# Token mixers: key columns share a slab with A values, scores and values swap banks, selection split in two, masks ahead of outputs, a new order of TensorE's steps

## The diff under test

- The index key's 72 columns and the values of A (256 columns) form slab 1, the values of C slab 4, the values of B alone slab 7. The values of A are read out of the bank in a step of their own.
- Scores of all maps lie in banks 6 and 7, the products with the values in banks 2 and 3; the branch projections swap their bank pairs.
- `select` takes a range of rounds: the second tile's first five rounds stand before the fifth rotation, the other three behind the mask of the second map. The mask of the first map stands before the sixth rotation.
- VectorE places the mask of the next map ahead of the output (`finish`) of this one.
- ScalarE's exponentials are a step `exp` of their own, and `ORDER` is redone.

```diff
-HEADS_QI, HEADS_KI, VALUES_AB, VALUES_C, GATE0 = 0, 1, 4, 7, 8
+HEADS_QI, HEADS_KI, VALUES_C, VALUES_B, GATE0 = 0, 1, 4, 7, 8
-IN_COLS = [[(QI, W)], [(KI, HD + IDX_HEADS)], [(QA, W)], [(QB, W)], [(VA, W // 2), (VB, W // 2)], [(Q1, W)], [(K1, W)], [(VC, W)]]
+KI_W = HD + IDX_HEADS
+IN_COLS = [[(QI, W)], [(KI, KI_W), (VA, W // 2)], [(QA, W)], [(QB, W)], [(VC, W)], [(Q1, W)], [(K1, W)], [(VB, W // 2)]]
@@ _order()
-    quarters(0, 10)
+    quarters(0, 9)
     step(("roots", 1), ("turn", 0))
+    quarters(9, 10)
+    step(("turn", 1))
     quarters(10, 11)
-    step(("turn", 1))
-    quarters(11, 12)
-    step(("scores", 0))
-    quarters(12, 13)
+    step(("values_a",), ("scores", 0))
+    quarters(11, 13)
+    step(("scores", 1))
+    quarters(13, 14)
     step(("roots", 2))
-    quarters(13, 14)
-    step(("scores", 1))
     quarters(14, 15)
-    step(("turn", 2))
-    quarters(15, 16)
-    step(("scores", 2))
-    quarters(16, 17)
+    step(("turn", 2), ("scores", 2))
+    quarters(15, 17)
+    step(("scores", 3))
+    quarters(17, 18)
     step(("roots", 3))
-    quarters(17, 18)
-    step(("scores", 3))
     quarters(18, 20)
     step(("turn", 3))
-    quarters(20, 25)
-    step(("roots", 4))
-    quarters(25, 27)
-    step(("turn", 4))
-    quarters(27, 29)
+    quarters(20, 26)
+    step(("roots", 4), ("scores", 4))
+    quarters(26, 28)
+    step(("turn", 4), ("exp", 4), ("scores", 5))
+    quarters(28, 30)
     step(("roots", 5), ("lambda",))
-    quarters(29, 31)
+    quarters(30, 33)
     step(("turn", 5))
-    quarters(31, 33)
-    step(("scores", 4))
     quarters(33, 34)
-    step(("probs", 4), ("scores", 5), ("values", 4))
-    quarters(34, 36)
-    step(("probs", 5), ("scores", 6), ("values", 5))
-    quarters(36, 38)
-    step(("probs", 6), ("scores", 7), ("values", 6))
-    quarters(38, 40)
-    step(("probs", 7), ("scores", 8), ("values", 7))
+    step(("probs", 4), ("exp", 5), ("scores", 6))
+    quarters(34, 35)
+    step(("values", 4), ("probs", 5))
+    quarters(35, 36)
+    step(("exp", 6), ("values", 5))
+    quarters(36, 37)
+    step(("probs", 6), ("scores", 7))
+    quarters(37, 38)
+    step(("exp", 7), ("values", 6))
+    quarters(38, 39)
+    step(("probs", 7), ("scores", 8))
+    quarters(39, 40)
+    step(("exp", 8), ("values", 7))
     quarters(40, 41)
     step(("scores", 9))
-    quarters(41, 43)
-    step(("probs", 9), ("scores", 10), ("values", 9))
-    quarters(43, 44)
+    quarters(41, 42)
+    step(("exp", 9))
+    quarters(42, 44)
+    step(("probs", 9), ("scores", 10))
+    quarters(44, 45)
+    step(("exp", 10), ("values", 9))
+    quarters(45, 46)
     step(("scores", 11))
-    quarters(44, 47)
+    quarters(46, 47)
+    step(("exp", 11))
+    quarters(47, 49)
     step(("probs", 11))
-    quarters(47, 48)
+    quarters(49, 50)
     step(("values", 11))
-    quarters(48, 52)
+    quarters(50, 54)
     step(("heads",))
-    quarters(52, 56)
+    quarters(54, 56)
@@ TensorE
-        def score_bank(m):
-            return 6 if m < NIDX else 2
+        SCORE, VALUE = 6, 2
+        SELECT_EARLY = 5
...
-                    if m == NIDX:
-                        pe.wait_ge(in_evac, EVACS * L + evacuated(VALUES_C + 1))
-                    elif m > NIDX:
+                    if m > NIDX:
...
+                    if u == 0:
+                        pe.wait_ge(qkT_act, NGROUPS * NT * (L + 1))
...
-                    if u >= 2:
+                    if u == 0:
+                        pe.wait_ge(in_evac, EVACS * L + evacuated(VALUES_B + 1))
+                    elif u >= 2:
                         pe.wait_ge(o_ready, UNITS * L + u - 1)
...
-                            mm = nc.tensor.matmul(bank[6 + u % 2][:, dv * h:dv * h + dv], probT[u][:, b, h, :],
+                            mm = nc.tensor.matmul(bank[VALUE + u % 2][:, dv * h:dv * h + dv], probT[u][:, b, h, :],
...
-                            mm = parts(bank[2 * (r % 2) + t][:, :], n, o_hi[:, k, P * t:P * t + P], o_lo[:, k, P * t:P * t + P],
+                            mm = parts(bank[2 * (1 - r % 2) + t][:, :], n, o_hi[:, k, P * t:P * t + P], o_lo[:, k, P * t:P * t + P],
@@ ScalarE
+                def values_a():
+
+                    for t in range(NT):
+                        act.wait_ge(heads_read, NGROUPS * NT * L + NT * GROUP_AT[HEADS_KI] + t + 1)
+                        nc.scalar.activation(qkv[:, t, VA:VA + W // 2], bank[IN_BANK[HEADS_KI] + t][:, KI_W:KI_W + W // 2],
+                                             ACT.Copy, scale=rstd[:, t:t + 1]).then_inc(in_evac, 1)
...
                         mm.then_inc(relu_done, 1)
-                        return
+
+                def exp(m):
+
+                    nk = P * (MAPS[m][1] + 1)
                     act.wait_ge(masked, SOFT * L + m - NIDX + 1)
@@ VectorE
-                def select(t):
+                def select(t, first, end):
+
                     nk = P * (t + 1)
-                    v.tensor_tensor(left[t][:, 0:nk], score[t][:, 0:nk], causal[:, t, 0:nk], ALU.add)
-                    dve.drain()
-                    for _ in range(TOPK // 8):
+                    if first == 0:
+                        v.tensor_tensor(left[t][:, 0:nk], score[t][:, 0:nk], causal[:, t, 0:nk], ALU.add)
+                        dve.drain()
+                    for _ in range(first, end):
                         v.max(m8[:, :], left[t][:, 0:nk])
                         dve.drain()
                         v.match_replace(left[t][:, 0:nk], m8[:, :], left[t][:, 0:nk], TAKEN)
                         dve.drain()
-
-                    v.tensor_scalar(picked[t][:, 0:nk], left[t][:, 0:nk], 2 * NEG, NEG, ALU.is_gt, ALU.mult)
-                    dve.drain()
-                    v.tensor_tensor(picked[t][:, 0:nk], picked[t][:, 0:nk], causal[:, t, 0:nk], ALU.add)
-                    dve.drain()
+                    if end == TOPK // 8:
+
+                        v.tensor_scalar(picked[t][:, 0:nk], left[t][:, 0:nk], 2 * NEG, NEG, ALU.is_gt, ALU.mult)
+                        dve.drain()
+                        v.tensor_tensor(picked[t][:, 0:nk], picked[t][:, 0:nk], causal[:, t, 0:nk], ALU.add)
+                        dve.drain()
 
...
                 rotate(0)
                 rotate(1)
+                index_sum(0)
                 rotate(2)
-                index_sum(0)
                 index_sum(1)
+                index_sum(2)
                 rotate(3)
-                index_sum(2)
-                select(0)
+                select(0, 0, TOPK // 8)
                 index_sum(3)
+                select(1, 0, SELECT_EARLY)
                 rotate(4)
+                mask(NIDX)
                 rotate(5)
-                select(1)
-                mask(NIDX)
...
                     if m in UNIT_OF:
                         probabilities_out(m)
-
-                        finish(m)
                     if m + 1 < len(MAPS):
                         dve.drain()
-                        if MAPS[m + 1][0] == "C1" and MAPS[m][0] == "B":
-
-                            dve.wait_ge(lexp_ready, L + 1)
-                            v.tensor_tensor(nlam[:, :], lexp[:, 1:2], lexp[:, 0:1], ALU.subtract)
-                            dve.drain()
-                            v.tensor_tensor(nlam[:, :], nlam[:, :], lamc[:, bass.ds(L, 1), 0:1].rearrange("q a b -> q (a b)"), ALU.subtract)
-                            v.tensor_tensor(subln[:, :], subln[:, :], lamc[:, bass.ds(L, 1), 1:2].rearrange("q a b -> q (a b)").broadcast_to([P, CV]), ALU.mult)
-                            dve.drain()
                         mask(m + 1)
+                    if m == NIDX:
+                        select(1, SELECT_EARLY, TOPK // 8)
+                    if m in UNIT_OF:
+
+                        finish(m)
+                        dve.drain()
+                    if kind == "B" and t == NT - 1:
+
+                        dve.wait_ge(lexp_ready, L + 1)
+                        v.tensor_tensor(nlam[:, :], lexp[:, 1:2], lexp[:, 0:1], ALU.subtract)
+                        dve.drain()
+                        v.tensor_tensor(nlam[:, :], nlam[:, :], lamc[:, bass.ds(L, 1), 0:1].rearrange("q a b -> q (a b)"), ALU.subtract)
+                        v.tensor_tensor(subln[:, :], subln[:, :], lamc[:, bass.ds(L, 1), 1:2].rearrange("q a b -> q (a b)").broadcast_to([P, CV]), ALU.mult)
+                        dve.drain()
```

More of the change, by code:

```diff
@@ L109 @@
 NROOTS = NGROUPS - 1
-EVACS = 2 * (IN_SLABS - NGROUPS)
+EVACS = 2 * (IN_SLABS - NGROUPS + 1)
 def evacuated(s):
-    return 2 * sum(1 for i in range(s) if i not in GROUP_AT)
+    return 2 * sum(1 for i in range(s) if i not in GROUP_AT or i == HEADS_KI)
 NSUM = 33
@@ L728, in quarter @@
                                 pe.wait_ge(heads_read, NGROUPS * NT * L + NT * GROUP_AT[before] + t + 1)
-                            else:
+                            if before == HEADS_KI or before is not None and before not in GROUP_AT:
                                 pe.wait_ge(in_evac, EVACS * L + evacuated(before) + t + 1)
```

(39 more changed lines are left out.)

## The program it belongs to

```python
def mixer_sublayer(x, ...):
    hn = rms_norm(x, norm_g)
    proj = hn @ w_in                                  # 1024 x 6728
    (qa, ka, va, qb, kb, vb, qi, ki, wi, q1, q2, k1, k2, vc, ga, gb, gc) = jnp.split(proj, ...)
    # A: causal attention, 4 heads of 64 (256 tokens are one block)
    o_a = moba_attention(norm_rope(qa), norm_rope(ka), va)
    # B: causal attention over the 64 keys that the indexer (8 heads) picks for each query
    logits = einsum(rope(qi), rope(rms_norm(ki))) * 64 ** -0.5
    score = einsum(wi, relu(logits));  _, sel = lax.top_k(score, 64)
    o_b = dsa_attention(norm_rope(qb), norm_rope(kb), vb, sel)
    # C: (softmax(q1 k1) - lam * softmax(q2 k2)) @ vc, 4 heads of 128, then an RMS norm per head
    o_c = rms_norm(diff_attention(q1, q2, k1, k2, vc, lam)) * (1 - lam_init)
    merged = sigmoid(ga) * (o_a @ w_proj_a) + sigmoid(gb) * (o_b @ w_proj_b) + sigmoid(gc) * (o_c @ w_proj_c)
    return x + merged @ w_out
# then x = x + hier_moe(rms_norm(x)): top group of 4, top 2 of its 8 experts, SwiGLU, 32 experts' weights
```

## Baseline

| what | value |
|---|---|
| median of three runs | 1477.34 us (1473.49 to 1478.3) |
| the profiled execution's own time | 1476.32 us |
| its span in the trace | 1474.5 us |
| TensorE matmuls busy | 1372.8 us (93%) |
| VectorE / ScalarE / GpSimd busy | 430.0 / 412.4 / 337.3 us |
| DMA | 479.75 MB, mean 325 GB/s |
| chain that ended last | PE 68%; DMA 17%; DVE 6%; ACT 4%; issue 3% |

### One profiled run, no edit

One profiled execution on the slowest core, in us unless ns is written; L12 is line 12 of the kernel. 1 busy time (PEld: TensorE's weight loads), 2 busy tenths in 40 slices (PEclk: granted clock), 3 DMA queues, 4 the chain that ended last, 5 costly groups with the idle time before them and its releaser, 6 DMA issues.

```text
span 1474.5 us, 18333 instructions
## 1 busy us (share of the span) xinstructions
PE 1372.8 (93%) x6608; PEld 793.0 (54%) x6608; DVE 430.0 (29%) x1090; ACT 412.4 (28%) x672; POOL 337.3 (23%) x152
## 2 busy tenths in 40 slices
PE   6999999899999999999978988998999999999997
PEld 5777777644444444433466876885444444444433
DVE  4455343421211211211155544344121121121111
ACT  3545464411111111111154555542111111111111
POOL 3675558300000000000046654781000000000000
PEclk9898999999999999999979999999999999999999
DMA  5435338879999999999933443496999999999995
GB/s 188 168 132 211 115 115 318 366 304 426 427 428 427 427 429 427 427 428 428 394 127 118 169 172 114 177 376 246 422 427 427 429 428 426 427 427 428 427 429 233
DMA packets 73358, 479.75 MB, mean 325 GB/s; under 512 B 11952, under 2 KB 17072, under 8 KB 48432
## 3 DMA queue, kind: packets, MB, share of 16 engines
q1 hardware_dynamic: 72544, 477.86, 79.0%
q10 hardware_dynamic: 720, 0.63, 0.2%
HBM read 477.42 MB, written 1.05 MB: 325 GB/s over the span
## 4 chain that ended last, share of the span: by engine, by line
PE 68%; DMA 17%; DVE 6%; ACT 4%; issue 3%; DVEq 2%; SPq 0%; ACTq 0%
PE bank L959 22%; DMA ring<-w_e_up 16%; PE bank L1000 13%; PE bank L708 7%; PE bank L710 7%; PE bank L709 7%; PE bank L1014 4%; PE bank L927 2%; PE bank L812 1%; ACT qkv L1173 1%; DVE y_lo L1686 1%; PE bank L980 1%; DMA ring<-w_in 1%; PE bank L781 1%; ACT y_hi L1246 1%
## 5 line engine op out<-in xcount | busy, mean ns | idle before, releaser
L1261 POOL TENSOR_TENSOR w_lo<-ring,w_hi 128x1024 fp32r<-128x1024 f32 (+1 forms) x144 | 327.7, 2298 | 653.8 <-ACT w_hi L1078 653.4
L959 PE MATMUL bank<-ring,units 128*64 128x512 f32 x2048 | 458.4, 600 | 19.3 <-DMA ring<-w_e_up 16.0
L959 PEld LDWEIGHTS bank<-ring,units 128*64 128x64 f32 x2048 | 146.5, 138 | 282.0 <-issue 270.6
L1000 PE MATMUL bank<-ring,qkv 128*64 128x512 f32 x1024 | 226.8, 594 | 4.1
L708 PE MATMUL bank<-w_hi,h_hi 128*128 128x512 f32 (+1 forms) x448 | 184.2, 411 | 1.9 <-ACT gates L1134 1.9
L709 PE MATMUL bank<-w_lo,h_hi 128*128 128x512 f32 (+1 forms) x448 | 178.8, 399 | 0.0
L710 PE MATMUL bank<-w_hi,h_lo 128*128 128x512 f32 (+1 forms) x448 | 178.5, 399 | 0.0
L1078 ACT ACTIVATE w_hi<-ring 128x1024 fp32r<-128x1024 f32 (+1 forms) x144 | 143.6, 1013 | 77.6 <-PE bank L710 65.6
L1000 PEld LDWEIGHTS bank<-ring,qkv 128*64 128x64 f32 x1024 | 84.7, 137 | 125.6 <-issue 124.9
L1238 ACT ACT_TABLE_LOAD x32 | 41.1, 1283 | 305.7 <-PE bank L959 305.7
L1686 DVE TENSOR_TENSOR y_lo<-bank,y_hi 128x512 fp32r<-128x512 f32 x64 | 44.3, 692 | 212.6 <-ACT y_hi L1244 179.6
(11 more groups left out here) (196 smaller groups left out, 1229.5 us busy)
## 6 DMA issues: line engine op xcount, KB each, us to landing
ring<-w_e_up SPq DMA_DIRECT2D x64, 2048.0 KB, 26.1
ring<-w_e_gate SPq DMA_DIRECT2D x64, 2048.0 KB, 25.9
ring<-w_e_down SPq DMA_DIRECT2D x62, 2048.0 KB, 25.2
ring<-w_in SPq DMA_DIRECT2D x24, 2048.0 KB, 7.8
ring<-w_out SPq DMA_DIRECT2D x4, 2048.0 KB, 9.0
ring<-w_in SPq DMA_DIRECT2D x4, 1024.0 KB, 6.5
ring<-w_proj_c SPq DMA_DIRECT2D x4, 1024.0 KB, 7.3
ring<-w_e_down SPq DMA_DIRECT2D x4, 1024.0 KB, 39.0
```

Source lines behind the costliest of these rows:

```text
L959: mm = nc.tensor.matmul(bank[4 + m][SLOTS * e:SLOTS * e + SLOTS, :], units[:, unit(q, u, c), SLOTS * e:SLOTS * e + SLOTS], slab(j, 2 * m + ...
L1000: mm = nc.tensor.matmul(bank[7 - h][SLOTS * e:SLOTS * e + SLOTS, :], hidT[:, c, SLOTS * e:SLOTS * e + SLOTS], slab(j, 4 + e)[:, D * c + W ...
L1261: nc.gpsimd.tensor_tensor(w_lo[:, n % QBUFS, 0:w], ring[slot_of(n // 4)][:, w * (n % 4):w * (n % 4) + w], w_hi[:, n % QBUFS, 0:w].bitcast( ...
```

## On the chip

Faster: a run takes 3.5% less time than it did.

| what | before | after |
|---|---|---|
| median | 1476.64 us (4 runs) | 1424.95 us (4 runs, 1424.11 to 1426.05) |
| span of the profiled execution | 1474.5 us | 1424.1 us |
| mean granted clock over the span | 0.97 | 0.985 |

The ratio is 0.9652, with a 95% interval of 0.9636 to 0.9668: about 52 us less by the medians, where 21 us were forecast.

What follows compares the result with a forecast made beforehand. TensorE was taken to set the end of the mixers. Per layer 6.5 (waits) + 1.5 (clock) + 3.6 (narrow slab) - 1 (losses) = about 10.6 us, 21 us for two, giving 1456 us, range 1440 to 1469 us.

Steps and rivals of the forecast that it cites:

- What bounds the kernel: Mixers: TensorE sets the end, and an earlier end of the mixer should pass through the expert stage whole.
- clock term: Input projection: the granted clock falls after waits, mean 0.82 over 20 us around the selection; 1.5 us per layer regained.
- wait term: Input projection: TensorE's waits behind index sums, first map's exponentials and masks, 9.6 us per layer, of which 6.5 us go.
- term for the narrow slab: Input projection: slabs of 328 and 256 columns replace 72 and 512, saving 3.6 us per layer.
- feared losses: End of the mixer: later attention outputs, two quarters instead of four before the branches, and denser VectorE; 1 us off.
- strongest rival: Before the branch quarters: longer map chain leaves TensorE standing 5 us a layer, clock drops, 1484 us; chance of slower 0.08.

## Review

### Why the kernel got 52 us faster and the forecast said 21

**The main cause.** TensorE hardly waits inside the two input projections any more, and its clock no longer falls there. Of the 52.6 us that the projections gave, 24.4 us are idle time (29.5 us before, 5.1 us after), 6.7 us are cheaper narrow matmuls, and about 21 us, the remainder, are clock: its mean was 0.93 and 0.95 before and is 1.00 after. Up to 6.7 us of the clock go with the narrow slab, which ran with a fall and no idle time beside it; the rest went when the waits did. That idle time pulls the clock down at a price of its own was shown without removing any work: matmuls that nobody reads, put into four waits per layer of the old kernel, raised the clock to 0.97 and 0.99 and made it 11.5 us faster.

**What bounds the kernel: right.** TensorE set the end of the mixers, and the shorter mixers were passed on almost whole, 52.6 us in them against 50.4 us of the span. The expert stage did not take it back.

**The clock term failed most.** The forecast put 1.5 us a layer on the clock, from one 20 us window around the selection with a mean of 0.82 and with the remark that the second layer loses less. About 21 us in both layers came back, against its 3. The whole stretch, 24 to 230 us, has a mean of 0.93, which lacks up to 14.4 us, and the second layer's 0.95 lacks up to 10.1 us. The term was sized by one stall instead of by the mean clock over the stretch, which the trace of the old kernel holds.

**The wait term was half of what went.** It took the three longest rows of TensorE's waits, behind the index sums, the first map's exponentials and the masks, 9.6 us a layer, and counted 6.5 of them. The stretch held 14.6 us of idle time and the change left 2.6 us, so 12 us a layer went. Small waits of 0.8 to 1.3 us behind the later maps were left out of the sum, and so was the reason to expect most of them to go: the new order puts a quarter more, 2.7 us of work, into most round trips. Between the transposes of the probabilities and the product with the values, for one, five of the six places had no quarter, and now have one each. (That this is what removed the small waits is read off the order; no run put single quarters back.)

**The term for the narrow slab was right, 3.6 us a layer forecast and 3.4 us measured, but it left out what hung on it.** The forecast priced the 72-column matmuls by how often they start. Around them the clock was 0.72 over 12 us in both layers of the old kernel, without any idle time; with 328 columns in their place it is 1.00. On the new order the slabs were worth 11.7 us in all, by putting the old ones back (1436.6 us).

**The pieces do not add.** Alone on the old kernel the new slabs gave 5 us (1470.65 us) and the second selection moved ahead of the fifth rotation 10 us (1465.8 us). That move together with earlier index sums gave nothing (1476.51 us), since TensorE then stood 8.8 us before the transposes of the fifth rotation's heads. The new order, masks, banks and split together, with the old slabs, gave 39 us. Which part of these 39 us belongs to the masks ahead of the outputs and which to TensorE's order was not separated.

**The feared losses did not come.** One microsecond a layer was taken off because two quarters fewer stand between the last transposes and the branches. The old kernel waited 1.0 us ahead of the branches, the new one does not. The forecast's strongest rival, a chain of maps that ends so late that TensorE stands there for 5 us a layer (1484 us), did not come about either.

The Trainium skill, "TensorE: Matmul & The Clock Gate", section "HAM oscillation — how this bites in real kernels", prices low clock as its duration times (1 - 1.2/2.4), half of it. The runs here agree only where TensorE has matmuls to do at the low level: with the selection put back in one piece ahead of the sixth rotation, the 20 us around the wait had a clock of 0.83, 3.4 us by that rule, and it cost 0.2 and 1.2 us in the two layers, because about half of it lay on the wait. The same page, section "Back-to-back issue gap", names about 81 ns for 128 columns in a stream of weight loads and matmuls. This case's 72 columns started every 110 ns, so that figure does not hold for this stream, and the measured one decides.

### What to carry to other kernels

Sum the waits of a stretch from its idle time, not from the longest rows, and multiply the stretch by what its mean granted clock lacks to 1.00: a change that removes the last waits gets the first and at most the second, which is an upper bound. Give each round trip to other engines a fixed piece of wide matmuls to hide behind, and move the other engine's order and TensorE's together: VectorE's new order alone only moved the wait here. Join a narrow operand to a wider one: 72 columns took almost as long as 256 here, 0.11 against 0.12 us.

### What the runs showed of the hardware

- 72 columns start every 0.11 us and 256 every 0.12 us in this stream of weight loads and matmuls; 328 take 0.15 and 512 take 0.23.
- The granted clock fell to the lower level around 48 matmuls of 72 columns without any idle time in the records (0.72 over 12 us, in both layers of the old kernel), and not with 328 columns in their place. In one layer of one run (the old kernel with four waits per layer filled) the same 48 ran at 1.00.
- The same wait of 2.0 us was followed by a fall in the old kernel (0.88 over 14 us) and by none with the second selection moved forward (1.00). So the price of a single wait in clock could not be read ahead from its length here.
- Low clock that lies on a wait is free: a wait of 6.1 us brought a clock of 0.83 over 20 us, which lacks 3.4 us, but it cost only 0.2 and 1.2 us in the two layers beside the idle time.
